# Attention scores and weighted values of a decoder block: three rounded-float products of high and low parts in place of plain float32 products

### What does this kernel compute?

```python
xn = rmsnorm(x, norm_mix)
z = xn @ w_in                      # 1024 x 8192: B, C, X, Q, K, V, G_A, G_B
branch_a = (bg * causal_dwconv(cg * xa, conv_a_w)) @ w_out_a
qh = rmsnorm(heads(q), q_norm)     # 8 heads x 256 x 128
kh = rmsnorm(heads(k), k_norm)
s  = einsum(qh, kh) * 128 ** -0.5  # causal mask
p  = softmax(s)
o  = einsum(p, heads(v))
merged = sigmoid(ga) * branch_a + sigmoid(gb) * (o @ w_out_b)
x = x + merged @ w_o
u = causal_dwconv(rmsnorm(x, norm_ffn) @ w_up, ffn_conv_w) + ffn_conv_b
x = x + (silu(u[..., :2816]) * u[..., 2816:]) @ w_down
```

### What does the change do?

The transposed Q and K, the values and the transposed probabilities are each split into a rounded high part and a low part, and each product of them becomes three rounded-float products (high x high, high x low, low x high). ScalarE, which copied Q, K and V out of PSUM before, now writes their high parts; it also takes the high part of the probabilities, a new copy. VectorE gets new steps: `value_lo` (four 128x512 subtractions in the V section), `qkT_lo_part` (two of 128x256 for each head, that of head 0 after the V section's last `split_lo`) and a subtraction in place of the copy of the probabilities. TensorE waits for the low parts before it forms the products. The parts lie in regions of `acts` that are free then.

```diff
--- before.py
+++ after.py
@@ -89,9 +89,7 @@
         ones = sb("ones", [P, P])
         diag = sb("diag", [P, TT, P])
         r_row = sb("r_row", [P, SEQ])
-        qkT = sb("qkT", [P, 2, 2, SEQ])
         probs = sb("probs", [P, 2, 3, P])
-        probsT = sb("probsT", [P, 2, 3, P])
         ssq = sb("ssq", [P, TT, 2, HEADS])
         rqk = sb("rqk", [P, TT, 2, HEADS])
         ssh = sb("ssh", [P, TT, 2])
@@ -105,6 +103,8 @@
         rsums = sb("rsums", [P, 2, 2])
 
 
+        qkT = acts[:, 1, 0:4, :, :].rearrange("p (b s) h t -> p b h s t", b=2)
+        probsT = acts[:, 1, 4:8, :, :].rearrange("p (b h) a t -> p b h (a t)", b=2)[:, :, :, 0:3 * P]
         gflat = gates[:].rearrange("p a k t -> p (a k t)")
         qflat = qkv[:].rearrange("p s t d -> p (s t d)")
         sq_tmp = gflat[:, 0:1024].rearrange("p (t d) -> p t d", t=TT)
@@ -180,6 +180,7 @@
         qk_normed, qk_turned, qkT_ready = sem("qk_normed"), sem("qk_turned"), sem("qkT_ready")
         scores_ready, max_found, negmax_ready = sem("scores_ready"), sem("max_found"), sem("negmax_ready")
         exp_done, sums_inverted, probs_ready = sem("exp_done"), sem("sums_inverted"), sem("probs_ready")
+        qkT_hi, probsT_hi, v_split = sem("qkT_hi"), sem("probsT_hi"), sem("v_split")
         probs_turned, probsT_ready, o_ready = sem("probs_turned"), sem("probsT_ready"), sem("o_ready")
         o_hi, branch_split = sem("o_hi"), sem("branch_split")
 
@@ -196,6 +197,14 @@
         def quarter(part, k, c):
 
             return part[:, 2 * c + k // 4, k % 4 * (UNIT // 4):(k % 4 + 1) * (UNIT // 4)]
+
+        def heads_of(bank):
+
+            return bank[:].rearrange("p (h d) -> p h d", h=4)
+
+        def value_part(part, c, t):
+
+            return acts[:, 0, 4 * c:4 * c + 4, part, t * P:(t + 1) * P]
 
         def quarter_count(k, c):
 
@@ -358,10 +367,12 @@
                         if not squares and c == 0:
                             act.wait_ge(xn_split, 1)
                         for t in range(TT):
-                            done = act.activation(qkv[:, bass.ds(i, 1), t, c * 512:(c + 1) * 512].rearrange("p a d -> p (a d)"),
-                                                  zb[2 * c + t][:], ACT.Copy, scale=rx[:, t:t + 1])
-                            if not squares:
-                                done.then_inc(qkv_copied, 1)
+                            if squares:
+                                act.activation(qkv[:, bass.ds(i, 1), t, c * 512:(c + 1) * 512].rearrange("p a d -> p (a d)"),
+                                               zb[2 * c + t][:], ACT.Copy, scale=rx[:, t:t + 1])
+                            else:
+                                act.activation(value_part(0, c, t), heads_of(zb[2 * c + t]), ACT.Copy,
+                                               scale=rx[:, t:t + 1]).then_inc(qkv_copied, 1)
                         if squares:
                             for t in range(TT):
                                 act.activation(sq_tmp[:, t, :], zb[2 * c + t][:], ACT.Square,
@@ -375,9 +386,16 @@
                 act.wait_ge(qk_turned, u + 1)
                 if u >= 2:
                     act.wait_ge(scores_ready, u - 1)
-                act.activation(qkT[:, u % 2, 0, :], qkT_ps[:, 0:SEQ], ACT.Copy, scale=prm[:, PC_QN:PC_QN + 1])
-                act.activation(qkT[:, u % 2, 1, :], qkT_ps[:, SEQ:2 * SEQ], ACT.Copy,
-                               scale=prm[:, PC_KN:PC_KN + 1]).then_inc(qkT_ready, 1)
+                for s in range(2):
+                    act.activation(qkT[:, u % 2, 0, s, :], qkT_ps[:, s * SEQ:(s + 1) * SEQ], ACT.Copy,
+                                   scale=prm[:, PC_QN + s:PC_QN + s + 1]).then_inc(qkT_hi, 1)
+
+            def probsT_hi_part(h):
+                act.wait_ge(probs_turned, h + 1)
+                if h >= 2:
+                    act.wait_ge(o_ready, h - 1)
+                act.activation(probsT[:, h % 2, 0, :], probsT_ps[:, 0:3 * P],
+                               ACT.Copy).then_inc(probsT_hi, 1)
 
             qkv_section(0, True)
             act.wait_ge(xn_ready, 1)
@@ -395,6 +413,7 @@
                 n = U_GA + u
                 if u:
                     split_step(n - 1)
+                    probsT_hi_part(u - 1)
                 act.wait_ge(negmax_ready, u + 1)
                 act.activation(probs[:, par, 0:2, :], probs[:, par, 0:2, :], ACT.Exp,
                                bias=negmx[:, par, 0:1], scale=SCALE, accum_out=psums[:, par, 0:1])
@@ -407,6 +426,8 @@
 
             for n in range(U_C, U_B):
                 split_step(n - 1)
+                if n == U_C:
+                    probsT_hi_part(HEADS - 1)
                 two = slice(2 * (n % 4), 2 * (n % 4) + 2)
                 copy_cross(n, u_feat[:, two, :] if n < U_X else conv_feat[:, two, :])
                 if n % 4 == 1:
@@ -610,7 +631,26 @@
                                           ALU.subtract).then_inc(xn_split, 1)
                     if not squares and s in (1, 2):
                         norm_qk(s - 1)
+                    if not squares and s % 2:
+                        value_lo(s // 2)
                     split_lo(s, i * SLOTS + (s + 5))
+
+            def value_lo(c):
+
+                for t in range(TT):
+                    dve.wait_ge(qkv_copied, 2 * c + t + 1)
+                    dve.scalar_tensor_tensor(out=value_part(1, c, t), in0=heads_of(zb[2 * c + t]), scalar=rx[:, t:t + 1],
+                                             in1=value_part(0, c, t).bitcast(F32),
+                                             op0=ALU.mult, op1=ALU.subtract).then_inc(v_split, 1)
+
+            def qkT_lo_part(h):
+
+                dve.wait_ge(qkT_hi, 2 * h + 2)
+                for s in range(2):
+                    ins = dve.scalar_tensor_tensor(out=qkT[:, h % 2, 1, s, :], in0=qkT_ps[:, s * SEQ:(s + 1) * SEQ],
+                                                   scalar=prm[:, PC_QN + s:PC_QN + s + 1],
+                                                   in1=qkT[:, h % 2, 0, s, :].bitcast(F32), op0=ALU.mult, op1=ALU.subtract)
+                ins.then_inc(qkT_ready, 1)
 
             def norm_qk(h):
 
@@ -631,10 +671,8 @@
 
             def attention_tail(h):
                 par = h % 2
-                dve.wait_ge(probs_turned, h + 1)
-                if h >= 2:
-                    dve.wait_ge(o_ready, h - 1)
-                dve.tensor_copy(probsT[:, par, :, :], probsT_ps[:, 0:3 * P].rearrange("p (a q) -> p a q", a=3)).then_inc(probsT_ready, 1)
+                dve.wait_ge(probsT_hi, h + 1)
+                dve.tensor_tensor(probsT[:, par, 1, :], probsT_ps[:, 0:3 * P], probsT[:, par, 0, :].bitcast(F32), ALU.subtract).then_inc(probsT_ready, 1)
 
             def attention_out(h):
                 dve.wait_ge(o_ready, h + 1)
@@ -646,6 +684,8 @@
             for u in range(HEADS):
                 par = u % 2
                 n = U_GA + u
+                if u == 0:
+                    qkT_lo_part(0)
                 if u + 2 < HEADS:
                     norm_qk(u + 2)
                 dve.wait_ge(scores_ready, u + 1)
@@ -670,6 +710,8 @@
                                   ALU.mult).then_inc(probs_ready, 1)
                 if u:
                     attention_out(u - 1)
+                if u + 1 < HEADS:
+                    qkT_lo_part(u + 1)
                 join_cross(n, gates[:, u // 4, 2 * (u % 4):2 * (u % 4) + 2, :])
 
 
@@ -969,9 +1011,9 @@
                 pe.wait_ge(qkT_ready, h + 1)
                 if h:
                     pe.wait_ge(max_found, h)
-                q, k = qkT[:, h % 2, 0, :], qkT[:, h % 2, 1, :]
-                pe.matmul(score_ps[:, 0:SEQ], q[:, P:SEQ], k, start=True, stop=True)
-                pe.matmul(score_ps[:, SEQ:SEQ + P], q[:, 0:P], k[:, 0:P], start=True, stop=True).then_inc(scores_ready, 1)
+                three_pass(score_ps[:, 0:SEQ], lambda p: qkT[:, h % 2, p, 0, P:SEQ], lambda p: qkT[:, h % 2, p, 1, :], True, True)
+                three_pass(score_ps[:, SEQ:SEQ + P], lambda p: qkT[:, h % 2, p, 0, 0:P], lambda p: qkT[:, h % 2, p, 1, 0:P],
+                           True, True).then_inc(scores_ready, 1)
 
             def turn_probs(h):
                 pe.wait_ge(probs_ready, h + 1)
@@ -985,10 +1027,10 @@
                 pe.wait_ge(probsT_ready, h + 1)
                 if h:
                     pe.wait_ge(branch_split, h)
-                pT = probsT[:, h % 2, :, :].rearrange("p a q -> p (a q)")
-                pe.matmul(o_ps[:, 0:SEQ], qkv[:, 2, 0, h * P:(h + 1) * P], pT[:, 0:SEQ], start=True, stop=False)
-                pe.matmul(o_ps[:, P:SEQ], qkv[:, 2, 1, h * P:(h + 1) * P], pT[:, SEQ:SEQ + P], start=False,
-                          stop=True).then_inc(o_ready, 1)
+                pT = probsT[:, h % 2, :, :]
+                three_pass(o_ps[:, 0:SEQ], lambda p: acts[:, 0, h, p, 0:P], lambda p: pT[:, p, 0:SEQ], True, False)
+                three_pass(o_ps[:, P:SEQ], lambda p: acts[:, 0, h, p, P:SEQ], lambda p: pT[:, p, SEQ:SEQ + P],
```

(3 more changed lines are left out.)

### What did one profiled run look like?

How to read it: one execution, slowest core, us unless ns; L and a number is a source line. 1 busy time by engine, 2 the same in 40 slices (tenths; PEclk the granted TensorE clock), 3 DMA queues, 4 the chain that set the end, 5 groups by cost and what they waited for, 6 DMA issues and landing times.

```text
span 457.6 us, 6688 instructions
## 1 busy us (share of the span) xinstructions
PE 452.9 (99%) x2418; PEld 390.3 (85%) x2418; DVE 356.7 (78%) x486; ACT 259.0 (57%) x321; POOL 11.6 (3%) x19
## 2 busy tenths in 40 slices
PE   9999999999999999999999999999999999999997
PEld 7888888888888888888888888888888888888885
DVE  4789674787884589868788569989988988988874
ACT  6887653746454654356455437667655656656631
POOL 1000220000000000000000030000000000000000
PEclk9999999999999999999999999999999999999999
DMA  8986754435255434455785255245655555456002
GB/s 254 358 324 263 283 189 178 167 110 185 92 184 185 175 130 164 177 183 192 264 324 183 93 183 201 84 178 223 236 183 183 183 189 191 180 191 219 39 0 92
DMA packets 14993, 84.76 MB, mean 185 GB/s; under 512 B 1664, under 2 KB 2048, under 8 KB 5632
## 3 DMA queue, kind: packets, MB, share of 16 engines
q1 hardware_dynamic: 14832, 84.39, 51.3%
q10 hardware_dynamic: 144, 0.14, 0.1%
HBM read 83.47 MB, written 1.05 MB: 185 GB/s over the span
## 4 chain that ended last, share of the span: by engine, by line
PE 86%; DVE 10%; ACT 2%; issue 1%; POOL 0%; ACTq 0%; POOLq 0%
PE bank L882 33%; PE bank L884 17%; PE bank L863 9%; PE bank L864 9%; PE bank L865 9%; PE bank L932 5%; DVE w_lo L541 4%; ACT w_hi L308 2%; DVE qkv L630 1%; DVE qkv L701 1%; PE bank L903 1%; PE bank L973 1%; PE bank L964 1%; PE bank L989 1%; DVE qkv L718 1%
## 5 line engine op out<-in xcount | busy, mean ns | idle before, releaser
L882 PE MATMUL bank<-acts,w_hi 128*128 128x512 f32 (+1 forms) x800 | 202.5, 395 | 0.2 <-DVE qkv L630 0.2
L541 DVE TENSOR_TENSOR w_lo<-raw,w_hi 128x2048 fp32r<-128x2048 f32 x73 | 166.8, 2289 | 33.6 <-ACT w_hi L308 33.3
L882 PEld LDWEIGHTS bank<-acts,w_hi 128*128 128x128 f32 x800 | 144.1, 189 | 26.8 <-DVE qkv L630 0.4
L308 ACT ACTIVATE w_hi<-raw 128x2048 fp32r<-128x2048 f32 x73 | 139.2, 1913 | 18.2 <-PE bank L865 14.4
L884 PEld LDWEIGHTS bank<-acts,w_lo 128*128 128x128 f32 x800 | 109.4, 190 | 8.1
L884 PE MATMUL bank<-acts,w_lo 128*128 128x256 f32 (+1 forms) x800 | 111.8, 282 | 0.0
L863 PE MATMUL bank<-w_hi,acts 128*128 128x512 f32 x184 | 72.2, 393 | 0.1
L864 PE MATMUL bank<-w_lo,acts 128*128 128x512 f32 x184 | 71.8, 390 | 0.0
L865 PE MATMUL bank<-w_hi,acts 128*128 128x512 f32 x184 | 71.7, 389 | 0.0
L863 PEld LDWEIGHTS bank<-w_hi,acts 128*128 128x128 f32 x184 | 34.6, 188 | 7.3 <-DVE acts L744 0.6
L865 PEld LDWEIGHTS bank<-w_hi,acts 128*128 128x128 f32 x184 | 34.5, 188 | 7.3
(11 more groups left out here) (102 smaller groups left out, 291.4 us busy)
## 6 DMA issues: line engine op xcount, KB each, us to landing
raw<-stream SPq DMA_DIRECT2D x73, 1024.0 KB, 4.8
raw<-stream SPq DMA_DIRECT2D x16, 256.0 KB, 7.1
x_tok<-x SPq DMA_DIRECT2D x4, 256.0 KB, 5.9
out<-qkv SPq DMA_DIRECT2D x4, 256.0 KB, 2.1
qkv<-xT SPq DMA_DIRECT2D x3, 256.0 KB, 6.7
qkv<-norm_ffn SPq DMA_DIRECT2D x1, 512.0 KB, 6.7
qkv<-xT ACTq DMA_DIRECT2D x1, 132.0 KB, 3.6
qkv<-xT SPq DMA_DIRECT2D x1, 128.0 KB, 5.4
```

What stands on the lines that cost most here:

```text
L308: act.activation(w_hi[:, slot, :], raw[:, slot, :], ACT.Copy).then_inc(hi_ready, 1)
L541: dve.tensor_tensor(w_lo[:, slot, :], raw[:, slot, :], w_hi[:, slot, :].bitcast(F32), ALU.subtract).then_inc(lo_ready, 1)
L882: pe.matmul(pair[:, a, :], weight_tile(0, k), operand(k, slice(0, 2 * SEQ)), start=k == 0, stop=False)
```

### How long did it take before?

| | |
|---|---|
| device time, median of 3 | 459.33 us |
| profiled execution: its time, its span | 459.34 us, 457.6 us |
| TensorE busy | 452.9 us, 99% |
| VectorE busy | 356.7 us, 78% |
| ScalarE busy | 259.0 us, 57% |
| stretch 95 to 165 us: TensorE, VectorE, ScalarE busy | 70.00, 48.72, 38.15 us |
| idle time of TensorE that the trace puts down to a wait on another engine | 1.0 us at the start, 0.2 us later |
| granted clock of TensorE, whole run | 1.00 |
| one 128x256 rounded-float matmul (L884), mean | 282 ns |
| one scalar_tensor_tensor of 128x256 from SBUF (L566), mean | 481 ns |

### What did the forecast say?

TensorE was taken to bound the attention. A late start at head 0 (+4.5 us) and the rounded products (+0.5) summed to +5.0, 464.3 us; the forecast was set at 464.8 for two upward risks, range 463.0 to 470.0.

### Did it help?

Slower: a run takes 1.5% more time than it did.

The changed kernel takes 466.12 us, the median of five runs (465.74 to 466.60), against 459.33 us: 6.8 us or 1.5% slower. The ratio is 1.0146, with a 95% interval from 1.0136 to 1.0157. The profiled execution took 465.74 us, with a span of 463.9 us.

A forecast was written before the change was run, and what follows sets the result against it.

The forecast's parts named there:

- TensorE bounds the attention, so its idle time goes to the end: Attention, 95 to 165 us: TensorE busy for all 70 us, VectorE for 48.72; TensorE's gains or losses go to the end.
- The low parts of head 0 come about 80.15 us, TensorE starts 4.5 us late: Scores of head 0: two 0.48 us VectorE steps follow a subtraction ending at 79.21 us; +4.5 us.
- The clock may fall behind the idle time: +2 us, chance 0.3: After TensorE's idle 4.5 us at head 0: granted clock may be lower for a while, +2 us, chance 0.3.
- Three rounded products cost 0.03 us more per place, +0.5 us in all: Scores of a head: three rounded products of each width take 0.69 us against 0.66; in 16 places +0.5 us.
- the floor of 0.11: Rounded 128-column matmuls: assumed to start every 0.11 us, like transposes and plain matmuls, a floor set by a weight load.
- the risk of 0.21: Rounded 128-column matmuls: may cost four cycles a column, 0.21 us; +0.3 us in 16 places, 469 us, chance 0.35.
- Later heads fit: Heads after head 0: VectorE gets about 1 us more per 7.7 us unit, was 70% busy, so should fit.
- The V splits and ScalarE's extra copy fall where there is room: V section splits and ScalarE's added copy: fall where both engines have room; no time added to the sum.

### Why was the prediction right on the cause and short on the size?

The prediction was slower, 464.8 us in a range from 463.0 to 470.0. The kernel measured 466.12 us, against 459.33 before. **The main cause is one late start: the low parts of Q and K of head 0 stand in VectorE's program behind the last slice of weights of the V section. TensorE, which is the bound, stands idle for 4.2 us at the scores of head 0, and then runs for 4.1 us at a granted clock of 0.58 on average, which costs 1.6 to 1.7 us more.** With the same operations in another order on VectorE (the low parts of head 0 ahead of the low values, and the slice of weights behind the scores' maxima) the kernel took 459.69 us, a ratio of 1.0003 [0.9993, 1.0013] to the kernel before.

Step by step:

- *TensorE bounds the attention, so its idle time goes to the end.* Right. It was busy for all of 95 to 165 us before; from the transposes of head 0 to those of head 1 it lost 6.09 us (12.78 against 6.69), and the span grew by 6.3.
- *The low parts of head 0 come about 80.15 us, TensorE starts 4.5 us late.* Right. They were ready at 80.22 us (79.35 + 0.87), and the scores started at 80.27 in place of 75.69: 4.58 us later, of which 0.22 had already passed before the transposes of head 0. The same wait put into the plain kernel, with no new operation, cost 5.7 us (465.26 us against 459.57 beside it), 0.9 less than the changed kernel on the same chip (466.16); what makes these 0.9 is not shown.
- *The clock may fall behind the idle time: +2 us, chance 0.3.* This is the term that was mis-sized. It stood beside the sum as a risk and belonged in it: the granted clock was 0.58 on average from 80.2 to 84.3 us, 4.1 x 0.42 = 1.7 us lost. All nine timed runs of the changed kernel show a mean granted clock of 0.992 to 0.995. With TensorE kept busy by 19 matmuls of ones during the same wait, the clock stayed at 1.00, and the kernel took 464.59 us against 466.16 on the same chip. The size of 2 us was fair, the chance was too low. That the forecast was no further off is in part luck: of the 5.5 us that it put on 459.3, 0.5 stood for the products, which did not cost that much, and so made up for some of the clock.
- *Three rounded products cost 0.03 us more per place, +0.5 us in all.* Too high: the six for the scores of a head take 0.64 us against 0.66 for the two plain ones. Nor does this gain arrive: a unit with the scores and the weighted values of a head takes TensorE 7.70 us against 7.68, as the transposes and weight products next to them start a little further apart, and from the transposes of head 1 to the end both kernels need 378.4 us. Of the 128-column passes, which had no row of their own before, one starts 0.06 us after the one ahead and the others 0.10 to 0.12 apart, while each of those of 256 columns takes 0.12. So neither the floor of 0.11 held for every pass, nor the risk of 0.21. The Trainium skill, "FP8 and Floating Point Precision" (TensorE Precision Notes), says that true float32 makes four passes through the array; the plain 256-column product fits that, with 0.44 us against 0.12 us for one rounded product of 256 columns. Three passes save little here: three of 256 columns take 0.36 us against 0.44, but three of 128 columns take 0.28 against 0.22.
- *Later heads fit.* Right as the changed kernel runs: no wait after head 0. But it rested on the delay itself. When head 0 no longer waited, head 1 did, for 0.8 us, and the kernel took 460.65 us. VectorE took up the scores of head 0 only behind the slice of weights, and its new steps for head 1, 0.88 us together, no longer fitted before TensorE arrived. That VectorE was 70% busy from 95 to 165 us says nothing about the first 10 us of the attention, which lie ahead of that stretch.
- *The V splits and ScalarE's extra copy fall where there is room.* Right by the run that took 459.69 us: all of them are in it, and VectorE's 9.8 us and ScalarE's 4.0 us of additional work don't show in its time.

By terms, against the 6.3 us of the span: 4.36 us of late start between the transposes and the scores of head 0, 1.73 of clock from there to the transposes of head 1, and 0.22 before the transposes of head 0. That last piece differs from execution to execution: the same program reached these transposes at 72.68 us in one profile and at 72.01 in another, and the run with TensorE kept busy, the same up to that point, at 74.34. The profiled execution of the changed kernel is the fastest of its five; the other 0.4 us of the median are in no trace.

### What carries over to other kernels?

On an engine that runs in program order, a new step costs what stands ahead of it, not what it takes: here two steps of 0.87 us together, placed behind a wait for another engine and a subtraction of 2.29 us, cost nearly all of the 6.8 us. Read from the timeline at which time the new input would be ready, at which time its reader asks for it, and do this for the first item of a pipeline, not only for the steady ones. When the bounding engine is TensorE and the forecast has it idle in one piece as long as the 4.2 us here, put the fall of the clock into the sum; and once such a wait is taken away, look at the next item before you count the gain.

### What did the runs show of the hardware?

- An idle piece of 0.9 us left the granted clock at 1.00; pieces of 4.2 us, in two different kernels, were followed by 0.50. When it falls and comes back differs: in a profile of the changed kernel it was 1.00 through the wait and again from 84.3 us, in one of the plain kernel with one wait more it had fallen before TensorE went on (0.89 on average from 76.0 to 80.4) and was 0.69 from 85.0 to 87.0. So one profile does not give the price for every execution; the changed kernel's nine had 0.992 to 0.995 over the whole run.
- Rounded-float products of 128 columns are not all half as long as those of 256: starts 0.06, 0.12 and 0.10 us apart, against 0.12. Which part the loading of the weights has in this was not tried.
- The waits of TensorE at two heads did not add here: with the low parts of head 0 formed just ahead of the slice of weights it waited 0.9 us at head 0 and not at head 1, with them ahead of the low values too it waited 0.8 us at head 1 alone, and the two kernels differ by 0.3 us (460.96 and 460.65), within the noise.
